# An attention stage whose filling matmuls are paced by a rate per step: the same rate, nearly, for early and late steps

### What does this kernel compute?

```python
def attn_shortconv_mixer(h, w_in, q_g, k_g, conv_w, w_out, tables):
    B, S = h.shape[0], h.shape[1]
    proj = h @ w_in
    q, k, v, gate_b, gate_c, conv_in = jnp.split(proj, splits, axis=-1)
    q = apply_axial_rope(rmsnorm(q.reshape(B, S, N_Q_HEADS, HEAD_DIM), q_g), tables)
    k = apply_axial_rope(rmsnorm(k.reshape(B, S, N_KV_HEADS, HEAD_DIM), k_g), tables)
    v = v.reshape(B, S, N_KV_HEADS, HEAD_DIM)
    attn_out = gqa_block_attention(q, k, v)          # softmax(q k^T / 8) v
    conv_out = gate_b * dwconv3(gate_c * conv_in, conv_w)
    return jnp.concatenate([attn_out, conv_out], axis=-1) @ w_out
...
def reference(x, ...):
    for i in range(DEPTH):                           # DEPTH = 4
        h = rmsnorm(x, g[0])
        mix = attn_shortconv_mixer(h, ...) if i % 2 == 0 else pool_mixer(h, ...)
        x = x + rmsnorm(mix, g[1])
        y = conv_ffn(rmsnorm(x, g[2]), ffn_w_up[i], ffn_conv_w[i], ffn_w_down[i])
        x = x + rmsnorm(y, g[3])
```

### What was edited?

`RATE` holds, for layers 0 and 2, the matmuls per step taken from the list before step 200 and from step 200 on.

```diff
 LOOPS = 256
-RATE = {0: (2.75, 1.9), 2: (2.45, 1.9)}
+RATE = {0: (2.6, 2.4), 2: (2.35, 2.3)}
```

### What did one profiled run look like?

The page is one execution under the profiler, slowest core; times in us unless marked ns, Lnnn a source line. Parts: engine busy times, 40 slices in busy tenths (PEclk is TensorE's granted clock), DMA queues, the critical chain, the costliest instruction groups (busy, mean ns, idle before and its releaser), DMA issues.

```text
span 3036.7 us, 43962 instructions; the slowest of 8 cores (3023.8 to 3036.7 us)
## 1 busy us (share of the span) xinstructions
PE 2829.7 (93%) x18422; PEld 1601.1 (53%) x18520; DVE 1915.2 (63%) x2431; ACT 1692.0 (56%) x2209; POOL 1323.2 (44%) x1184
## 2 busy tenths in 40 slices
PE   4899988999999999999978999889999999999988
PEld 1333323666665665666632333356666666566655
DVE  3556665838678584837464575677484867867372
ACT  3677765536555555535446777835455555554343
POOL 4302364617455362525251124574372744545242
PEclk8999999999999999999989999999999999999999
DMA  6211323666556564666612022257574655668686
GB/s 162 46 19 32 63 36 62 106 110 113 98 98 112 89 115 80 107 113 105 114 35 49 12 52 49 43 83 119 101 118 81 115 94 98 113 106 142 105 135 102
DMA packets 74742, 268.12 MB, mean 88 GB/s; under 512 B 7984, under 2 KB 9136, under 8 KB 74544
## 3 DMA queue, kind: packets, MB, share of 16 engines
q0 software_dynamic: 61632, 241.20, 47.8%
q1 hardware_dynamic: 12912, 24.10, 2.9%
HBM read 498.05 MB, written 8.39 MB: 167 GB/s over the span
## 4 chain that ended last, share of the span: by engine, by line
PE 68%; DVE 18%; ACT 6%; POOL 2%; DMA 2%; issue 2%; another core or an unknown queue 0%; SPq 0%; DVEq 0%; ACTq 0%; POOLq 0%
PE ps L253 68%; DVE tmp L267 8%; DVE hT L267 3%; DVE at L267 2%; ACT pt L259 1%; ACT tmp L258 1%; DMA w<-w_up 1%; POOL at L263 1%; ACT L259 1%; DMA sink<-sinT 1%; POOL xT L263 1%; ACT ps L259 1%; DVE den L287 1%; DVE ev L267 1%; ACT ps L258 1%
## 5 line engine op out<-in xcount | busy, mean ns | idle before, releaser
L253 PE MATMUL ps<-hT,w 128*128 128x342 bf16 (+6 forms) x9488 | 1527.4, 318 | 56.7 <-DMA w<-w_up 19.4
L253 PEld LDWEIGHTS ps<-hT,w 128*128 128x128 bf16 x9536 | 916.3, 98 | 636.0 <-issue 63.3
L267 DVE SCALAR_TENSOR_TENSOR tmp<-ps,prm,tmp 128x682 f32<-128x682 f32 (+4 forms) x1056 | 968.4, 927 | 381.9 <-ACT tmp L258 361.9
L258 ACT ACTIVATE tmp<-ps,prm 128x682 f32<-128x682 f32 (+4 forms) x528 | 436.3, 829 | 613.8 <-PE ps L253 612.9
L253 PE MATMUL ps<-act,w 128*128 128x340 bf16 (+7 forms) x4046 | 623.3, 310 | 19.4 <-DVE act L267 14.9
L259 ACT ACTIVATE pt<-ps,cst 128x1024 bf16<-128x1024 f32 x512 | 538.9, 1111 | 171.9 <-PE ps L253 171.8
L253 PEld LDWEIGHTS ps<-act,w 128*128 128x128 bf16 x4048 | 394.9, 98 | 222.3 <-DVE act L267 16.9
L263 POOL TENSOR_TENSOR act<-tmp,tmp 128x682 bf16<-128x682 f32 (+4 forms) x252 | 413.5, 1641 | 172.0 <-ACT tmp L258 170.6
L299 POOL DMA_DIRECT2D w<-w_up x264 | 152.4, 577 | 445.3 <-PE ps L253 403.8
L258 ACT ACTIVATE sqa<-ps 128x340 bf16<-128x340 f32 (+5 forms) x176 | 79.9, 454 | 351.8 <-PE ps L253 351.6
L258 ACT ACTIVATE tmp<-tmp 128x682 f32<-128x682 f32 (+4 forms) x264 | 201.8, 765 | 27.6 <-DVE tmp L267 27.3
(11 more groups left out here) (122 smaller groups left out, 2320.4 us busy)
## 6 DMA issues: line engine op xcount, KB each, us to landing
w<-w_up POOLq DMA_DIRECT2D x264, 512.0 KB, 5.3
w<-w_dn POOLq DMA_DIRECT2D x92, 704.0 KB, 7.2
w<-w_out POOLq DMA_DIRECT2D x32, 512.0 KB, 5.3
w<-w_in POOLq DMA_DIRECT2D x22, 512.0 KB, 6.9
xT<-xT SPq DMA_DIRECT2D x3, 2048.0 KB, 9.9
cos<-cosT SPq DMA_DIRECT2D x13, 256.0 KB, 3.1
wp<-w_pool POOLq DMA_DIRECT2D x6, 512.0 KB, 5.0
wlate<-w_dn POOLq DMA_DIRECT2D x4, 704.0 KB, 18.7
```

The source lines that it names most:

```text
L253: return self.ride(self.e.matmul(out, lhsT, rhs, start=start, stop=stop), last)
L258: return self.ride(self.e.activation(out=out, in_=in_, func=func, scale=scale), last)
L267: return self.ride(self.e.scalar_tensor_tensor(out=out, in0=in0, scalar=scalar, in1=in1, op0=op0, op1=op1), last)
```

### How long did it take before?

| what | value |
|---|---|
| median of 3 runs | 3037.4 us |
| the profiled execution | 3038.27 us |
| its span, slowest core (core 4) | 3036.7 us |
| spans of all cores | 3023.8 to 3036.7 us |
| TensorE busy | 2829.7 us (93%) |
| VectorE busy | 1915.2 us (63%) |
| ScalarE busy | 1692.0 us (56%) |
| GpSimd busy | 1323.2 us (44%) |
| chain that ended last | TensorE 68%, VectorE 18%, ScalarE 6% |

### What was predicted before the run?

TensorE was taken to bound both attention stages. Steady part 0, collisions 0.6 x 7 - 0.45 x 7, about 1 us gain, plus a little from the steady part, gave 3034.5 us, range 3026 to 3044 us.

### Faster or slower?

The edit hardly moved the run time (+0.43%).

The changed kernel takes 3052.9 us in the median of 6 runs (3046.75 at the lowest). Against the kernel before, the ratio is 1.0043, with a 95% interval of 1.0030 to 1.0056: slower by 0.43%, or 9 to 17 us. The kernel before took 3036.93 to 3040.17 us undisturbed, the changed one 3046.75, 3047.78, 3052.61 and 3053.19.

The account below looks back on a forecast made before the run.

Parts of the forecast that it names:

- The steady part is worth 0, give or take 2 us: Layers 0 and 2: no matmul is removed, some move past step 200, steps without filling stay about as many; 0 ± 2 us.
- a little: Unquantified small gain from the steady part, added to the about 1 us from collisions to reach 3034.5 us.
- What can move the end is a collision: VectorE's quotient meets GpSimd's residual adds and squares; it took 7.95 us and TensorE waited 8.8 us for the bank behind it.
- Some 7 us may go in layer 0: Layer 0, quotient at step 180: GpSimd's burst moves from near step 168 to 177; gain 8.8 - 1.6, given 60%.
- In layer 2 there 7 us may be lost: Layer 2: burst moves from near step 178 to 186, so the step 196 quotient falls into its middle; 7 us loss, 45%.
- -4 and +3: The weighted collision terms: layer 0 gain 0.6 x 7 us, layer 2 loss 0.45 x 7 us.
- strongest way to the other side: Layer 0's collision stays and a second arises in layer 2, each about 8 us long; 3045 us, no separate chance given.

### Why was the prediction wrong?

The main cause of the measured loss of 0.43% is one VectorE instruction in layer 2. The quotient at step 228 (numerator times reciprocal of the denominator, 0.69 us when undisturbed) falls with the new rates into a run of GpSimd's adds and squares and takes 10.44 us. TensorE waits 6.3 us behind it, on all eight cores, and then works at the lower clock for a while (0.74 mean from 1947 to 1967 us, where it was 1.00 before). Layer 2's exponentials span 376.2 us instead of 366.7, and the profiled execution grew by the same 9.5 us. Taking the quotients seven steps later, with the new rates kept, brought layer 2 back to 366.7 us, and the stretch from the matmuls just before this hold to the last exponential from 44.8 to 35.5 us on core 0, although the quotient of step 196 stayed held (7.8 us). With both taken off VectorE and done by GpSimd, layer 2 took 361.5 us. The ratio allows 9 to 17 us: up to 7.5 us of the loss may lie elsewhere, and no trace shows them.

**"The steady part is worth 0, give or take 2 us": right.** The prediction held that TensorE is bound by its own matmuls at the old rates and the new, so that moving some past step 200 saves nothing. With all quotients but the last taken off VectorE, so that none can be held, the new rates cost 2.2 us in layer 0 and gained 3.5 us in layer 2, 1.3 us together. The forecast of 3034.5 us still took "a little" off for this part: its sum gives 1 us of gain, and 3037.4 - 3034.5 is 2.9, so some 2 us of it had no ground. With only the late rate of layer 2 raised from 1.9 to 2.3 that layer took 366.4 us against 366.7: heavier late steps cost nothing.

**"What can move the end is a collision": right as a mechanism.** Its price was mis-sized. The prediction took it as the difference of two waits, 8.8 - 1.6, about 7 us. The late hold of layer 2 cost 9.3 us (44.8 - 35.5) for 6.3 us of waiting, and the lower clock stood behind it. In one run with the quotients seven steps later, four cores had such a hold in layer 0 and four did not: 396 to 399 us against 385 to 387. Core 4 waited 4.7 us and lost 9.0 against core 0. The opposite case was seen too: with only layer 2's early rate lowered, a quotient was held 10.37 us, TensorE waited 4.4 us, and the layer was only 0.5 us longer than before.

The Trainium skill, page "SBUF — State Buffer", sections on the two separate sides and on who interferes with whom, says that a VectorE instruction with two SBUF inputs contends with a GpSimd one that reads SBUF, that the port pair is an exclusive lock held for the whole instruction, and that the other side fully blocks. The trace agrees that these two block each other. The one-SBUF-input reciprocals beside the same run kept their length (2.55 us for three, and 2.56 us for three with GpSimd idle). But the trace shows more than one instruction's worth: 10.44 us against GpSimd instructions of 1.03 to 1.27 us, so nine of them passed ahead of the waiting quotient. Here the measurement decides.

**"Some 7 us may go in layer 0" (60%): this step failed.** The quotient that it spoke of, at step 180, did get free: it took 0.69 us instead of 7.95, and TensorE's wait of 8.8 us behind it went. But the sum took the gain as that wait less 1.6 us and put at nothing what would come instead. TensorE now waited 2.1 us for the convolution, 3.9 us in three pieces for GpSimd's late squares and 3.3 us for a later copy. Its idle time in the layer fell by only 3.6 us (from 22.8 to 19.2), and its busy time rose by 4.2 us for the same matmuls, as the clock fell near each of the three (to a mean of 0.83, 0.77 and 0.83 in 10 us) where it had fallen once, behind the single wait (0.70). So layer 0 went from 390.7 to 390.9 us. The quotient of step 196 now fell into GpSimd's run, as the prediction had reckoned for layer 2 but not for layer 0, and was held 11.05 us. That by itself was nearly free: with the quotients moved to GpSimd and the new rates kept, layer 0 still took 390.5 us. With the old rates and the same move it took 388.3 us, with 3.3 us of TensorE's wait left for the squares alone. The backlog of GpSimd is itself part of the price. It is not a floor, though: with the quotients seven steps later, the four cores that had no late hold took 384.7 to 387.5 us, 3 to 6 below the old rates.

**"In layer 2 there 7 us may be lost" (45%): it happened, and mostly at another place.** I named the quotient at step 196. It was held (7.99 us on core 0, up to 10.39 on others) but TensorE's wait for it was 1.55 us on core 0 and at most 4.42; the costly one was that at step 228, in GpSimd's second run, which the sum left out. Only both rates together put it there: with the late rate alone layer 2 took 366.4 us, with the early one alone 367.2 us. The right sum was 0 in layer 0 and 9.5 in layer 2, where I had -4 and +3. The forecast's strongest way to the other side, two collisions and 3045 us, came nearer to the result (3047.8 us profiled, 3052.9 in the median), though it assumed that layer 0 kept its old collision and layer 2 gained one.

### What carries over to other kernels?

A rate that only moves work in time can still cost: it moves every coincidence between engines downstream. Before retuning one, look in the timeline for single instructions many times longer than their kin, and price each by the span of its stage, not by TensorE's wait alone: the hold of 10.44 us cost layer 2 over 9 us, the one of 11.05 us in layer 0 less than one. An instruction that reads two SBUF operands on VectorE beside a GpSimd engine with a backlog was a lottery here, decided by fractions of a microsecond and differently on cores of the same run; it is better to take the coincidence away (here by moving the quotient to GpSimd: layer 2 from 376.2 to 361.5 us) than to tune its moment.

### What was not expected of the hardware?

- A held VectorE instruction can be passed over between GpSimd instructions many times, nine in the hold of 10.44 us. In layer 2 of the changed kernel it finished with GpSimd's next weight-transfer issue: 1942.33 + 10.44 = 1952.77 us, the issue at 1952.17 for 0.59 us; 1895.61 + 7.99 = 1903.60 us, the issue at 1902.99 for 0.59 us. After both of these issues GpSimd also paused for 0.70 us, waiting for a VectorE copy. Not every hold ends so. The one of 4.12 us in the kernel before outlasted an issue that ended at 1900.93 us and finished at 1902.56, while GpSimd's next two squares took 2.50 us instead of 2.03; the one in its layer 0 ended when GpSimd stopped to wait for VectorE. And a quotient that starts in the last 0.2 us of an issue is held all the same (1942.33 us, the issue until 1942.51). Why GpSimd keeps the turn is not shown by any run here.
- GpSimd's instructions in such a hold run at their undisturbed length (1.04 and 1.26 us). Where VectorE's instruction got turns in between, as in the scaling of the output tiles, both were longer: 1.49 and 1.70 us on GpSimd.
- The price of TensorE's idle time depends on what the clock does after it. The same wait of 2.76 us in layer 2 of the changed kernel was followed by the lower level on six cores (1.06 us for four value matmuls) and by the full one on cores 4 and 6 (0.62 us). After 6.30 us of waiting in layer 2 of the changed kernel the granted clock was 0.50, the level of 1.2 GHz, for 5 us, and four score matmuls took 1.04 us instead of 0.60. By windows:

```profile
1953.00:1958.00 5.00, 4.49 (x16) 0.50 0.64 108
1958.00:1963.00 5.00, 5.00 (x29) 0.83 0.00 0
1963.00:1968.00 5.00, 4.11 (x26) 1.00 0.30 42
```
